# The scan's transposes on two PSUM banks, the gate projections on one bank and placed ahead of them, the norm's diagonal one pass later

### What is the reference?

```python
h = rmsnorm(x, g_mix)
q, k, v, z, xbc, dt_raw, gates = jnp.split(h @ w_in, split_at, axis=-1)
...
def step(hc, inp):                       # one chunk of the scan
    acs = jnp.cumsum(ac, axis=1)
    seg = acs[:, :, None] - acs[:, None, :]
    decay = jnp.where(tri, jnp.exp(jnp.where(tri, seg, 0.0)), 0.0)
    cb = jnp.einsum('bign,bjgn->bijg', cc, bc)
    dx = dtc[..., None] * xc
    y = jnp.einsum('bijg,bijgr,bjgrp->bigrp', cb, decay, dx)
    y = y + jnp.einsum('bign,bgrpn->bigrp', cc, hc) * jnp.exp(acs)[..., None]
    last = acs[:, -1]
    wj = jnp.exp(last[:, None] - acs)[..., None] * dx
    h_new = hc * jnp.exp(last)[..., None, None] + jnp.einsum('bjgn,bjgrp->bgrpn', bc, wj)
    return h_new, y
...
y = (y + d_skip[:, None] * xs).reshape(b, l, D_INNER)
yb = rmsnorm(y * jax.nn.silu(z), g_ssm)
gate_a, gate_b = jnp.split(jax.nn.sigmoid(gates + b_gate), 2, axis=-1)
x = x + (gate_a * (ya @ w_proj_a) + gate_b * (yb @ w_proj_b)) @ w_out
```

### What does the change do?

- x's transposes alternate between banks 3 and 4: the groups k = 0 and 2 go to bank 3, group 1 (and C and B's products) to bank 4. Each waits for the reader of its own bank.
- The norm's transposes of blocks 0 to 2 alternate between banks 4 and 3 in place of bank 4 alone.
- The gates of prompt tiles all use bank 2, so each waits for the Tanh that reads the gate before it; the sample tile keeps banks 2 and 3.
- On TensorE and ScalarE the pass's gate comes ahead of the next block's `ssd_cb` and `ssd_x` and of the norm's transposes, not behind them.
- On VectorE the diagonal of the block before (`ssd_dg`) is made in pass g = 2, behind `ssd_m` and ahead of `ssd_y`, in place of pass g = 1 behind `ssd_y`.

```diff
--- before.py
+++ after.py
@@ -352,6 +352,10 @@
         p_end, a_end, o_end = sig("p_end", 6), sig("a_end", 6), sig("o_end", 6, 16)
 
 
+        def g_bank(T, c):
+
+            return 2 + (c % 2 if T.nb == 1 else 0)
+
 
         def w_loads(i):
             return sum(len(plan[k]) if k < NPLAN else 1 for k in range(i % NSLOT, i + 1, NSLOT))
@@ -589,9 +593,9 @@
             def ssd_cb(T, b):
                 t, nt, cb = T.t, T.bs, T.cols(b)
                 if b >= 3:
-                    pe.wait_ge(*d_yb.at(t, 4 * (b - 3) + 3))
+                    pe.wait_ge(*d_yb.at(t, 4 * (b - 3) + 2))
                 elif b > 0:
-                    pe.wait_ge(*a_xm.at(t, 3 * (b - 1) + 2))
+                    pe.wait_ge(*a_xm.at(t, 3 * (b - 1) + 1))
                 else:
                     pe.wait_ge(*d_ya.at(t, 7))
                 ins = None
@@ -602,13 +606,17 @@
             def ssd_x(T, b, k):
 
                 t, nt, cb = T.t, T.bs, T.cols(b)
-                if k == 0:
+                if k == 1:
                     pe.wait_ge(*a_cb.at(t, b))
-                else:
-                    pe.wait_ge(*a_xm.at(t, 3 * b + k - 1))
+                elif k == 2:
+                    pe.wait_ge(*a_xm.at(t, 3 * b))
+                elif b >= 3:
+                    pe.wait_ge(*d_yb.at(t, 4 * (b - 3) + 3))
+                elif b > 0:
+                    pe.wait_ge(*a_xm.at(t, 3 * (b - 1) + 2))
                 ins = None
                 for i, c in enumerate(((16, 17, 18, 19, 0, 1, 2, 3), range(4, 12), range(12, 16))[k]):
-                    ins = pe.transpose(out=bankb(4)[0:nt, i * 128:(i + 1) * 128], in_=R1[:, c, cb], identity=identb)
+                    ins = pe.transpose(out=bankb((3, 4, 3)[k])[0:nt, i * 128:(i + 1) * 128], in_=R1[:, c, cb], identity=identb)
                 ins.then_inc(*p_xm.inc(t, 3 * b + k))
 
             def ssd_seg(T, u):
@@ -651,17 +659,18 @@
 
             def ssd_yT(T, b, k):
                 t, nt, nb = T.t, T.bs, T.nb
-                bk = 4 + k if b == nb - 1 else 4
+                bk = 4 + k if b == nb - 1 else 4 - k % 2
                 if k == 0:
                     pe.wait_ge(*d_dg.at(t, b))
-                    if b == nb - 1:
+                if b == nb - 1:
+                    if k == 0:
                         pe.wait_ge(*d_hs.at(t, 4 * nb - 1))
-                    elif b + 2 < nb:
-                        pe.wait_ge(*a_xm.at(t, 3 * (b + 2) + 2))
-                    else:
-                        pe.wait_ge(*d_yb.at(t, 4 * (b - 1) + 3))
-                elif b < nb - 1:
-                    pe.wait_ge(*d_yb.at(t, 4 * b + k - 1))
+                elif k >= 2:
+                    pe.wait_ge(*d_yb.at(t, 4 * b + k - 2))
+                elif b + 2 < nb:
+                    pe.wait_ge(*a_xm.at(t, 3 * (b + 2) + 1 + k))
+                else:
+                    pe.wait_ge(*d_yb.at(t, 4 * (b - 1) + 2 + k))
                 ins = None
                 for c in range(4):
                     cc = 4 * k + c
@@ -669,9 +678,13 @@
                 ins.then_inc(*p_ybT.inc(t, 4 * b + k))
 
             def gate(T, c):
-                if c >= 2:
+                if T.nb > 1 and c >= 1:
+                    pe.wait_ge(*a_gt.at(T.t, c - 1))
+                elif c >= 2:
                     pe.wait_ge(*a_gt.at(T.t, c - 2))
-                mm_fm(bank(2 + c % 2)[:, 0:T.ncol], weights(T, W_G + c // 4), c % 4, hT, T.ncol).then_inc(*p_g.inc(T.t, c))
+                elif c == 1:
+                    pe.wait_ge(*a_xm.at(T.t, 2))
+                mm_fm(bank(g_bank(T, c))[:, 0:T.ncol], weights(T, W_G + c // 4), c % 4, hT, T.ncol).then_inc(*p_g.inc(T.t, c))
 
             def proj_a(T, c):
                 if c == 0:
@@ -694,6 +707,8 @@
                     ssd_y(T, u)
                     if u + 2 < 4 * nb:
                         ssd_seg(T, u + 2)
+                    for c in range(4 * u // nb, 4 * (u + 1) // nb):
+                        gate(T, c)
                     if g == 0 and b + 1 < nb:
                         ssd_cb(T, b + 1)
                         ssd_x(T, b + 1, 0)
@@ -703,8 +718,6 @@
                     if g >= 2 and b > 0:
                         ssd_yT(T, b - 1, 2 * g - 4)
                         ssd_yT(T, b - 1, 2 * g - 3)
-                    for c in range(4 * u // nb, 4 * (u + 1) // nb):
-                        gate(T, c)
                 for c in range(8):
                     proj_a(T, c)
                 for k in range(4):
@@ -969,12 +982,12 @@
                     act.wait_ge(*p_st.at(t, 4 * (b - 2) + 3))
                 x = x_tm(T, b)
                 if k == 0:
-                    act.activation(out=bm_tm[b % 2][0:nt, :], in_=bankb(4)[0:nt, 0:512], func=AF.Copy)
-                    act.activation(out=x[0:nt, 0:512], in_=bankb(4)[0:nt, 512:1024], func=AF.Copy).then_inc(*a_xm.inc(t, u))
+                    act.activation(out=bm_tm[b % 2][0:nt, :], in_=bankb(3)[0:nt, 0:512], func=AF.Copy)
+                    act.activation(out=x[0:nt, 0:512], in_=bankb(3)[0:nt, 512:1024], func=AF.Copy).then_inc(*a_xm.inc(t, u))
                 elif k == 1:
                     act.activation(out=x[0:nt, 512:1536], in_=bankb(4)[0:nt, :], func=AF.Copy).then_inc(*a_xm.inc(t, u))
                 else:
-                    act.activation(out=x[0:nt, 1536:2048], in_=bankb(4)[0:nt, 0:512], func=AF.Copy).then_inc(*a_xm.inc(t, u))
+                    act.activation(out=x[0:nt, 1536:2048], in_=bankb(3)[0:nt, 0:512], func=AF.Copy).then_inc(*a_xm.inc(t, u))
 
             def ssd_dec(T, u):
                 t, nt, s = T.t, T.bs, u % 2
@@ -998,7 +1011,7 @@
                         act.wait_ge(*o_st[n % 2].at(n // 2))
                 if c >= 2:
                     act.wait_ge(*a_g.at(T.t, c - 2))
-                act.activation(out=th, in_=bank(2 + c % 2)[:, 0:T.ncol], func=AF.Tanh, scale=0.5, bias=C('bgate', c)).then_inc(*a_gt.inc(T.t, c))
+                act.activation(out=th, in_=bank(g_bank(T, c))[:, 0:T.ncol], func=AF.Tanh, scale=0.5, bias=C('bgate', c)).then_inc(*a_gt.inc(T.t, c))
                 act.wait_ge(*a_gt.at(T.t, c))
                 act.activation(out=gates[:, c, 0:T.ncol], in_=th, func=AF.Copy, scale=0.5, bias=0.5).then_inc(*a_g.inc(T.t, c))
 
@@ -1288,7 +1301,7 @@
 
             def ssd_yb(T, b, k):
                 t, nt = T.t, T.bs
-                bk = 4 + k if b == T.nb - 1 else 4
+                bk = 4 + k if b == T.nb - 1 else 4 - k % 2
                 dve.wait_ge(*p_ybT.at(t, 4 * b + k))
                 dve.tensor_tensor(out=ybT[:, b, 4 * k:4 * k + 4, 0:nt], in0=bank(bk).rearrange("p (k t) -> p k t", k=4)[:, :, 0:nt],
                                   in1=C('gssm', 4 * k, 4).unsqueeze(2).to_broadcast([128, 4, nt]), op=ALU.mult).then_inc(*d_yb.inc(t, 4 * b + k))
@@ -1305,9 +1318,9 @@
                     b, g = divmod(u, 4)
                     if u + 1 < 4 * nb:
                         ssd_m(T, u + 1)
+                    if g == 2 and b > 0:
+                        ssd_dg(T, b - 1)
                     ssd_y(T, u)
-                    if g == 1 and b > 0:
-                        ssd_dg(T, b - 1)
                     if g >= 2 and b > 0:
                         ssd_yb(T, b - 1, 2 * g - 4)
                         ssd_yb(T, b - 1, 2 * g - 3)
```

### Where does the old version spend its time?

The page is one execution under the profiler, slowest core; times in us unless marked ns, Lnnn a source line. Parts: engine busy times, 40 slices in busy tenths (PEclk is TensorE's granted clock), DMA queues, the critical chain, the costliest instruction groups (busy, mean ns, idle before and its releaser), DMA issues.

```text
span 4814.4 us, 78472 instructions; the slowest of 8 cores (4755.8 to 4814.4 us)
## 1 busy us (share of the span) xinstructions
PE 3900.2 (81%) x26427; PEld 2225.8 (46%) x26427; DVE 2470.2 (51%) x4188; ACT 2312.4 (48%) x3639; POOL 840.2 (17%) x969
## 2 busy tenths in 40 slices
PE   5776778789987987779887998789987987789755
PEld 2433635346543734337443645346533734337333
DVE  3453525556555734457465646555545735446233
ACT  4461426734575434734465346734574434734242
POOL 1021400213012200123003210212012200122111
PEclk9888999899998998989998999899989998987756
DMA  9829983024411352023421353034412343023646
GB/s 204 167 53 168 202 220 125 11 99 167 154 57 64 135 185 102 35 90 135 178 92 52 127 188 118 10 108 162 152 54 67 138 179 106 31 81 113 159 161 242
DMA packets 184267, 588.58 MB, mean 122 GB/s; under 512 B 27878, under 2 KB 112094, under 8 KB 128147
## 3 DMA queue, kind: packets, MB, share of 16 engines
q0 software_dynamic: 135760, 463.15, 33.2%
q1 hardware_dynamic: 48121, 120.42, 6.9%
HBM read 557.80 MB, written 81.47 MB: 133 GB/s over the span
## 4 chain that ended last, share of the span: by engine, by line
PE 60%; ACT 12%; DMA 11%; issue 8%; DVE 7%; ACTq 0%; DVEq 0%; POOL 0%; SPq 0%; POOLq 0%
PE PS L485 19%; PE PS L399 18%; PE PS L392 12%; PE PS L725 4%; ACT R L947 3%; DMA wsl<-wscr 3%; DMA wsl<-w_in 3%; DMA wscr<-wsl 1%; DMA wsl<-w_up 1%; ACT R L1013 1%; DVE R L1293 1%; PE PS L611 1%; DVE SCR L1183 1%; PE PS L548 1%; PE PS L625 1%
## 5 line engine op out<-in xcount | busy, mean ns | idle before, releaser
L485 PE MATMUL PS<-hTw,wsl 128*128 128x258 bf16 (+1 forms) x9216 | 1100.3, 282 | 64.5 <-DMA wsl<-w_up 23.9
L485 PEld LDWEIGHTS PS<-hTw,wsl 128*128 128x128 bf16 x9216 | 917.7, 100 | 249.6 <-issue 79.1
L1358 DVE SCALAR_TENSOR_TENSOR SCR<-PS,cst_sb,SCR 128x512 f32<-128x512 f32 (+1 forms) x864 | 592.5, 693 | 148.8 <-ACT SCR L1064 101.0
L399 PE MATMUL PS<-wsl,hTw 128*128 128x512 bf16 (+2 forms) x2376 | 545.4, 381 | 122.3 <-DVE SCR L1378 29.7
L392 PE MATMUL PS<-hTw,wsl 128*128 128x512 bf16 (+1 forms) x2304 | 571.3, 398 | 17.2 <-DMA wsl<-w_in 8.8
L1451 POOL DMA_DIRECT2D wsl<-wscr x400 | 219.8, 550 | 2018.5 <-PE PS L399 1078.0
L1183 DVE SCALAR_TENSOR_TENSOR SCR<-PS,cst_sb,SCR 128x512 f32<-128x512 f32 (+1 forms) x648 | 443.3, 693 | 170.4 <-ACT SCR L903 123.8
L1064 ACT ACTIVATE SCR<-PS,cst_sb 128x512 f32<-128x512 f32 (+1 forms) x432 | 315.7, 733 | 382.9 <-PE PS L485 360.4
L845 ACT ACTIVATE SCR<-xt 128x1024 bf16<-128x1024 f32 (+1 forms) x66 | 69.8, 1057 | 848.9 <-DVE xt L1337 497.6
L399 PEld LDWEIGHTS PS<-wsl,hTw 128*128 128x128 bf16 (+1 forms) x2376 | 220.6, 102 | 376.3 <-issue 193.6
L399 PE MATMUL PS<-wsl,R 128*128 128x512 bf16 (+1 forms) x1584 | 357.9, 389 | 20.1 <-DMA wsl<-w_down 11.9
(11 more groups left out here) (177 smaller groups left out, 5268.6 us busy)
## 6 DMA issues: line engine op xcount, KB each, us to landing
wsl<-wscr POOLq DMA_DIRECT2D x384, 1024.0 KB, 5.9
wscr<-wsl SPq DMA_DIRECT2D x48, 1024.0 KB, 9.3
wsl<-w_in POOLq DMA_DIRECT2D x20, 1024.0 KB, 18.1
R<-xp SPq DMA_DIRECT2D x32, 512.0 KB, 7.8
xt<-xp SPq DMA_DIRECT2D x32, 512.0 KB, 12.4
yp<-xt SPq DMA_DIRECT2D x32, 512.0 KB, 3.4
wsl<-w_up POOLq DMA_DIRECT2D x24, 512.0 KB, 13.9
wsl<-w_down POOLq DMA_DIRECT2D x6, 1024.0 KB, 18.9
```

The costliest lines, as they stand in the source:

```text
L399: ins = pe.matmul(out, lhsT=src[:, koff + kc, b * 128: b * 128 + bs], rhs=slot[:, kc, 0:ncols], start=(start and kc == 0), stop=(stop and ...
L485: ins = pe.matmul(cv2(pair)[:, half, 0:255 + width], lhsT=slot[:, kc, c * 128:(c + 1) * 128], rhs=hTw[:, kc, t0:t0 + 255 + width], start=( ...
L1358: dve.scalar_tensor_tensor(out=acc, in0=cv_in(T, u % 4, tap), scalar=C('fw', ch * 3 + tap), in1=acc, op0=ALU.mult, op1=ALU.add).then_inc(* ...
```

### What were the times without the change?

| | |
|---|---|
| median of 3 runs | 4785.47 us |
| the profiled execution | 4816.16 us, span 4814.4 us |
| spans of the 8 cores | 4755.8 to 4814.4 us |
| PE busy | 3900.2 us (81%) |
| DVE busy | 2470.2 us (51%) |
| ACT busy | 2312.4 us (48%) |
| POOL busy | 840.2 us (17%) |
| mean granted TensorE clock, by die | 0.902 and 0.893 |

### What was expected?

TensorE's waits bound the eight prompt tiles' scans; blocks 1 to 3 fall from about 29 to 23 us, block 0 gives 2 to 3, less handshakes: 18 us per tile, 8 x 18 = 144, 4785 - 144 = 4641; predicted 4640, range 4580 to 4725 us.

### What happened to the run time?

New time over old: 0.9535, so faster.

The changed kernel takes 4565.76 us, the median of 4 runs (4563.14 to 4570.28). Against the kernel before, the ratio is 0.9535, with a 95% interval of 0.9517 to 0.9552: 4.65% faster, about 222 us of 4785. Runs in which the cores of one die had a lower granted clock and took longer are left out of every ratio and of every time given for an experiment. The forecast was 4640 us with a range from 4580: the direction was right and the size too small.

The account below looks back on a forecast made before the run.

Parts of the forecast that it names:

- What bounds the scan: Scans of the eight prompt tiles: TensorE sets the end, but through waits.
- the pass without transposes: Undisturbed pass of a scan: takes 3.89 us, about VectorE's own work in a pass, near 4.0 us.
- The first block: Block 0 of each prompt tile's scan: gives 2 to 3 us.
- A deduction for handshakes: Sum over a tile's blocks: part is lost to handshakes, leaving 18 us per tile; the part lost is given no size.
- The other three blocks: Blocks 1 to 3 of each prompt tile's scan: each takes about 29 us now and about 23 after.
- slow gate: Blocks 1 to 3: gate at the lower clock, 3.26 us instead of 1.90; about 1.4 us should go from each.
- The gate as filler of idle time: Scan passes on TensorE: the change puts 1.9 us of gate where TensorE idled.
- The stall left by the diagonal: Blocks 1 to 3: ScalarE comes late to the diagonal, so about 2 to 3 us per block moves to the next pass.
- What follows the scan is unchanged: After each prompt tile's scan: no change expected.

### Why the prediction had the direction right and the size wrong

**The main cause.** All transposes of the scan went through PSUM bank 4, and each group waited until ScalarE or VectorE had emptied the one before. In one tile's scan of 114.7 us TensorE waited 12.3 us before x's transposes and 13.8 us for VectorE's emptying between the norm's. With both kinds on two banks these waits are zero. With the banks alone (two for the transposes, one for the gates), the gates and the diagonal left where they were in every engine's order, three of four runs took 4562.27 to 4566.40 us, against 4563.14 to 4570.28 for the whole change and about 4785 before. The fourth took 4623.37 us. With two banks for x's transposes alone it was 4646.58 to 4654.60 us (ratio 0.970). The lengths of the scans agree, as means of all tiles and cores: 117.0 us before, 100.4 with two banks for x's, 89.1 with two for both, 90.1 after the whole change. So x's banks bring 3.0% and the norm's the rest. The two halves pay in different ways: x's saves 9.4 us of idle time per scan and 7.2 us by a higher granted clock, the norm's 11.6 us of idle time and nothing by the clock.

The Trainium skill, Perfetto Trace Analysis, Matmuls under Optimizing Tensor Performance, says that independent matmul groups should go round different PSUM banks, so that one is emptied while the next is computed. The runs here agree: ratio 0.970 with two banks for x's transposes, 0.956 with two for both (interval 0.943 to 0.969).

**What bounds the scan: right, with one wrong reading.** The prediction said that TensorE sets the end through waits, not through its own work. Of the 26.6 us that a scan lost (the mean of eight, in the two traced cores) 21.1 us was TensorE's idle time, and 5.4 us the same matmuls at a higher granted clock. But it took the pass without transposes, 3.89 us, as bound by VectorE's work of about 4.0 us. TensorE had no idle time in that pass (busy 3.89 of 3.89 us), so its own work fills it; VectorE was busy for 3.72 us of it. After the change the first block is such a stretch as a whole: in the tile looked at TensorE was busy for 22.69 of 22.69 us.

**The first block: the term that was mis-sized, and the step that failed.** The prediction gave it 2 to 3 us. Together with the start of the scan it went from 32.0 to 21.7 us in the mean of the eight tiles, 10.3 us less (in the tile looked at 31.1 to 22.7). The second block's x is transposed in the first block, so the first block had waits at bank 4 of its own. They were there to be read in TensorE's timeline of the kernel before, 0.84 + 1.27 + 1.48 + 2.35 = 5.9 us (start, us, line, count [idle <-releaser]):

```profile
2516.58 1.01 PE L611 MATMUL PS<-mk_sb,R 128*128 128x128 bf16 x8 [0.84 <-ACT SCR L962]
...
2521.85 0.58 PE L611 MATMUL PS<-mk_sb,R 128*128 128x128 bf16 x4 [1.27 <-ACT kTb L975]
...
2527.51 0.61 PE L611 MATMUL PS<-mk_sb,R 128*128 128x128 bf16 x8 [1.48 <-ACT SCR L962]
2527.95 3.26 PE L392 MATMUL PS<-hTw,wsl 128*128 128x512 bf16 x8
...
2536.49 0.38 PE L611 MATMUL PS<-mk_sb,R 128*128 128x128 bf16 x4 [2.35 <-ACT kTb L975]
```

In the mean of the eight tiles 5.9 us of the 10.3 was idle time and 4.4 us the clock. In the tile looked at the first gate still ran at the lower level of 1.2 GHz before (3.26 us for 8 matmuls of 512 columns, where 1.90 us is what they take at 2.4), and after it did not.

**A deduction for handshakes: no row behind it.** The prediction took about 2.5 us per tile off its own sum without a wait or a duration to stand for it, and no run shows such a term. The nearest to it is that the other three blocks gave 1.8 us less than their 18.

**The other three blocks: the total about right, one term not.** The prediction took 6 us from each, 18 in all: 3 us of x's waits, 3 us of the norm's and 1.4 us of slow gate, less 2 to 3 us of stall. Measured, as means of the eight tiles, were 29.0 to 24.4, 30.5 to 24.2 and 24.7 to 19.4 us: 4.6, 6.3 and 5.3 us, 16.2 in all, of which 15.2 was idle time. The clock gave back only 1.0 us in the three blocks together, not the 1.4 us of slow gate in each: in most tiles a part of these blocks still runs at the lower level (mean granted clock of the second block 0.86 or 0.87 in six tiles, 1.00 in two). That the total came near is partly luck, as x's waits of 3 us do not stand in the last block, where no x is prepared (the prediction put that block at 29 us; it was 24.7), while the norm's were more than 3 us in each (13.8 us in three).

**The whole gap.** Against the forecast of 18 us per tile, 26.6 were measured. The first block accounts for 7.8 us of the difference (10.3 in place of 2.5) and the deduction for 2.5, less 1.8 us that the other blocks fell short of. The range, which began at 4580 us, was drawn around the reduced sum.

**The gate as filler of idle time: wrong.** The prediction counted on 1.9 us of gate where TensorE had idled. With the gates put back behind the transposes, all else as in the change, the ratio was 0.9546 (0.9519 to 0.9574): no loss. With the gates placed ahead alone and the banks as before the kernel was 1.6% slower (1.0159). The gate did fill some idle time there, 2.9 us per scan of the waits before the norm's transposes. But ScalarE works in a fixed order too, and handles the gate, 0.69 and 0.63 us, before it empties the products that the next transposes wait for. That wait went from 1.51 to 1.97 us in the second block and from 1.48 to 3.19 in the first, where a table load (`ACT_TABLE_LOAD`, 1.28 us) stands ahead of the gate's Tanh, and x's waits in all grew by 3.3 us per scan. So nothing was won on idle time, and 5.5 of the 6.6 us that a scan grew by was the same matmuls at a lower granted clock. Why the clock was lower with about the same idle time was not tested.

**The stall left by the diagonal: at most half as large as forecast.** Of the 2 to 3 us per block at most 1.2 came: in the tile looked at TensorE waited 3.1 us before one matmul group and 0.4 before another for VectorE, in three blocks. Of this only 1.1 us stands in the passes right behind the diagonal; the rest may as well come from VectorE's products, which grew longer in the denser scan (993 to 1166 ns and 978 to 1216 ns). Beside it 7.1 us of waits for the diagonal itself stayed. The later diagonal matters only with the gates ahead: put back early it cost 0.9% there (ratio 0.9623), the next pass waiting 1.21 us for VectorE; with the gates behind it cost nothing (scans of 89.1 and 89.0 us).

**What follows the scan is unchanged: right.** The second weight slab of the attention's projection came 1.91 us late in the tile looked at, but over the eight tiles the stretch from the projection's start to the merge grew by 0.2 us per tile only. In the mean of the eight cores the span fell by 229 us, of which 215 lie in the scans of the prompt tiles; where the other 14 us came from was not traced.

### What carries over to other kernels?

When several small products share one PSUM bank, add up every wait before them in one whole round, the first block included, and take the second bank from a user that can do with one. Here the gates gave theirs up. Placed ahead of the transposes they do not wait for their single bank in the traced core; placed behind, they wait for it for 2.7 us per scan, in place of other waits of the same size. Before moving filler work ahead on TensorE, look at the engine that must empty it: if that engine works in a fixed order, the filler delays the very copy that is waited for. A wait that is gone can also bring back clock, but not for every slow matmul that is seen: here 4.4 us in the first block and 1.0 us in the other three. And a deduction from a sum of rows needs a row of its own.

### What did the runs show of the hardware?

VectorE's products of two SBUF operands take about twice as long beside GpSimd's work. The same 128x1024 bf16 product (L1276), in VectorE's timeline after:

```profile
2457.47 0.68 DVE L1276 TENSOR_TENSOR SCR<-SCR 128x1024 bf16<-128x1024 bf16 x1
...
2459.53 0.68 DVE L1293 TENSOR_TENSOR hst<-hst,PS 128x512 f32<-128x512 f32 x1
...
2461.45 1.70 DVE L1276 TENSOR_TENSOR SCR<-SCR 128x1024 bf16<-128x1024 bf16 x1
```

and what GpSimd did meanwhile:

```profile
2455.96 1.05 POOL L1477 TENSOR_TENSOR hst<-hst,SCR 128x512 f32<-128x512 f32 x1
2459.82 1.16 POOL L1484 TENSOR_TENSOR vb<-SCR,R 128x512 bf16<-128x512 f32 x1 [2.82 <-DVE SCR L1290]
...
2461.54 1.05 POOL L1477 TENSOR_TENSOR hst<-hst,SCR 128x512 f32<-128x512 f32 x1
```

The product at 2457.47 ran with GpSimd idle, 0.68 us; the one at 2461.45 beside GpSimd's, 1.70 us. The sum with an operand in PSUM, at 2459.53, took 0.68 us though GpSimd began at 2459.82. All the scans of this core say the same: of the 128x1024 product 49 ran with GpSimd idle, in 0.69 us at most, and 79 beside it, 1.53 us in the mean; all 132 sums with an operand in PSUM (L1293) ran beside it and took 0.68 us at most. In the denser scan VectorE and GpSimd meet more often: 79 of these products against 53 before, and 102 of the 128x512 ones against 58. In the tile looked at the mean went from 993 to 1166 ns, and that of the 128x512 product from 978 to 1216, together 16 x (0.173 + 0.238) = 6.6 us more of VectorE per scan. The Trainium skill, SBUF — State Buffer, Who interferes with whom, says that a VectorE instruction with two SBUF inputs contends with a GpSimd instruction that reads SBUF. The trace agrees: 1.70 us is 0.68 and nearly GpSimd's 1.05.

What now holds the diagonal up is ScalarE's norm, in the second block after:

```profile
2444.08 1.91 ACT L1026 ACTIVATE R<-vb 128x2048 bf16<-128x2048 bf16 x1
...
2446.16 1.28 ACT L1028 ACT_TABLE_LOAD   x1
...
2449.45 1.28 ACT L1014 ACT_TABLE_LOAD   x1
```

Each norm brings one table load (`ACT_TABLE_LOAD`) in its own chain and one before the next gate's Tanh, 1.28 us each. Taking them out was not tried.
